# Block 0 of the expert queries made head by head on all 128 lanes

**Profile.** The page is one execution under the profiler, slowest core; times in us unless marked ns, Lnnn a source line. Parts: engine busy times, 40 slices in busy tenths (PEclk is TensorE's granted clock), DMA queues, the critical chain, the costliest instruction groups (busy, mean ns, idle before and its releaser), DMA issues.

```text
span 765.4 us, 6742 instructions; the slowest of 8 cores (761.6 to 765.4 us)
## 1 busy us (share of the span) xinstructions
PE 564.0 (74%) x2642; PEld 304.4 (40%) x2642; DVE 357.0 (47%) x592; ACT 142.1 (19%) x187; POOL 195.2 (26%) x163
## 2 busy tenths in 40 slices
PE   5999999999999999997951265544555555556565
PEld 4875666777787869534420011101111011111111
DVE  3985675343134432454399994343333433333101
ACT  4846463331224211011200000000000000000101
POOL 0110011000000000003355748643445434433000
PEclk9999999999999999998985597668565766555899
DMA  8997666989787679997999999999999999999995
GB/s 262 341 336 257 212 192 202 319 278 294 241 289 221 221 239 338 338 340 259 318 338 345 336 331 337 337 340 344 328 341 343 337 338 335 336 345 343 322 341 205
DMA packets 32722, 231.85 MB, mean 303 GB/s; under 512 B 3681, under 2 KB 3825, under 8 KB 5041
## 3 DMA queue, kind: packets, MB, share of 16 engines
q0 software_dynamic: 19152, 137.37, 53.1%
q1 hardware_dynamic: 13250, 93.61, 37.6%
q10 hardware_dynamic: 288, 0.43, 0.2%
HBM read 230.87 MB, written 0.52 MB: 302 GB/s over the span
## 4 chain that ended last, share of the span: by engine, by line
PE 48%; DVE 18%; another core or an unknown queue 16%; DMA 11%; issue 4%; ACT 2%; POOL 1%; DVEq 0%; SPq 0%; POOLq 0%; ACTq 0%
PE psum L796 8%; DMA late<-peer_u,vbuf 6%; DVE late L1607 5%; DVE ring L1607 5%; PE psum L1157 5%; PE psum L736 3%; PE psum L818 3%; PE psum L768 3%; DMA ring<-peer_v,vbuf 3%; PE psum L738 3%; PE psum L737 3%; PE psum L769 3%; PE psum L770 3%; DVE ring_more L1607 3%
## 5 line engine op out<-in xcount | busy, mean ns | idle before, releaser
L1157 PE MATMUL psum<-ring,late 128*64 128x512 f32 x328 | 122.3, 891 | 121.8 <-DMA ring<-peer_v,vbuf 83.7
L1157 PEld LDWEIGHTS psum<-ring,late 128*64 128x64 f32 x328 | 27.0, 182 | 217.6 <-DMA ring<-peer_v,vbuf 132.6
L1607 DVE SCALAR_TENSOR_TENSOR late<-late 128x2048 f32<-128x2048 f32 x27 | 61.7, 2290 | 69.7 <-DMA late<-peer_u,vbuf 69.7
L491 POOL DMA_INDIRECT ring<-peer_v,vbuf x41 | 70.1, 1710 | 89.4 <-PE psum L1157 60.3
L1178 DVE TENSOR_TENSOR w_parts<-ring,w_parts 128x2048 fp32r<-128x2048 f32 x23 | 52.7, 2292 | 56.9 <-ACT w_parts L503 56.8
L1607 DVE SCALAR_TENSOR_TENSOR ring<-ring,late 128x2048 f32<-128x2048 f32 x23 | 52.6, 2293 | 51.4 <-DMA ring<-peer_u,vbuf 51.4
L1157 PE MATMUL psum<-ring_more,late 128*64 128x512 f32 x112 | 38.2, 819 | 26.9 <-DMA ring_more<-peer_v,vbuf 26.9
L697 ACT ACTIVATE vbuf<-vbuf 128x16 f32<-128x16 f32 x4 | 0.9, 216 | 288.8 <-DVE late L1607 263.1
L503 ACT CAST w_parts<-ring 128x2048 fp32r<-128x2048 f32 x24 | 45.6, 1900 | 42.7 <-PE psum L753 17.7
L736 PE MATMUL psum<-act,w_parts 128*128 128x512 f32 (+1 forms) x128 | 49.2, 384 | 0.0
L738 PE MATMUL psum<-act,w_parts 128*128 128x512 f32 (+1 forms) x128 | 46.5, 364 | 0.0
(11 more groups left out here) (249 smaller groups left out, 907.9 us busy)
## 6 DMA issues: line engine op xcount, KB each, us to landing
ring<-weights SPq DMA_DIRECT2D x68, 1024.0 KB, 10.9
late<-weights SPq DMA_DIRECT2D x7, 1024.0 KB, 12.1
ring<-x_tok SPq DMA_DIRECT2D x4, 1024.0 KB, 9.8
ring_more<-weights SPq DMA_DIRECT2D x4, 1024.0 KB, 17.1
ring<-x_t SPq DMA_DIRECT2D x3, 1024.0 KB, 18.6
ring<-weights SPq DMA_DIRECT2D x2, 512.0 KB, 9.0
ring<-gate_w SPq DMA_DIRECT2D x1, 1024.0 KB, 26.4
late<-sub_keys POOLq DMA_DIRECT2D x1, 1024.0 KB, 11.9
```

The costliest lines, as they stand in the source:

```text
L491: pool.indirect_dma_start(buffer(n), None, peer_u if what == "u" else peer_v, bass.IndirectOffsetOnAxis(experts[:, r:r + 1], 0)).then_inc( ...
L1157: last = nc.tensor.matmul(psum[OWN * e:OWN * (e + 1), H_BANKS[i]], spread[:, b % 2, k], v_rows[:, BLOCK * c:BLOCK * (c + 1)], start=False, ...
L1607: nc.vector.scalar_tensor_tensor(out=row, in0=row, scalar=1.0, in1=n2, op0=ALU.mult, op1=ALU.mult, accum_out=dots[:, r:r + 1]).then_inc(s_ ...
```

**Timings so far.**

| what | us |
|---|---|
| three timed runs | 771.23, 821.42, 773.96 (median 773.96) |
| the profiled execution | 767.1 |
| span of its slowest core (core 0) | 765.4 |
| span of core 5 | 764.4 |
| spans of all cores | 761.6 to 765.4 |

**Task.**

```python
q = einsum('td,de->te', x, w_q).reshape(T, 8, 2, 128)       # x is the normed h
s = einsum('thcd,hckd->thck', q, sub_keys)                   # 128 keys on each of two sides
sc, si = top_k(s, 16)
cand = (sc[:, :, 0, :, None] + sc[:, :, 1, None, :]).reshape(T, 8, 256)
top_sc, top_ci = top_k(cand, 16)
experts = i1 * 128 + i2                                      # i1, i2: si picked by top_ci
gates = softmax(top_sc)
a = gelu(einsum('td,thkd->thk', x, expert_u[experts]))
out = einsum('thk,thkd->td', gates * a, expert_v[experts])
```

**Modification.** Block 0's two heads are made one after the other. Tiles `M_Q` and `M_Q+1` now hold the 256 columns of head 0 (8 features each), `M_Q+2` and `M_Q+3` those of head 1; `first_queries` makes 8 matmuls of 256 columns of each. ScalarE copies 256 columns instead of 512; TensorE folds head 0 (`turn_first(0)`) in the middle of tile `M_Q+2` and scores it (`first_scores(0)`) after that tile; head 1 follows after `M_Q+3`. Each head's scores are made on both lane halves, so that all 128 lanes route the same head. There are now five routes: 0 and 1 for the heads 0 and 1, 2 to 4 for blocks 1 to 3. Of the 8 ranks that half a route finds, lanes 0 to 63 write the first four and lanes 64 to 127 the other four into four columns of `experts`, so that a gather still brings 128 rows. Half a route of these two frees 4 gathers instead of 8. Expert numbers and gates of routes 0 and 1 take two or four small instructions instead of one. ScalarE makes the exponentials of routes 0 and 1 ahead of `n2` and ahead of the rows of block 1. VectorE does routes 0 and 1, dots 0 to 3, route 2, dots 4 to 7, route 3, dots 8 to 15, `spread`, route 4. Tile `M_Q+8` waits until route 1 has copied its scores.

```diff
-EARLY_DOTS = 4
+FIRST_FEATURES = ((0, 1, 2, 3, 8, 9, 10, 11), (4, 5, 6, 7, 12, 13, 14, 15))
+FIRST_BANKS, FOLD_BANKS, SCORE_BANKS = (2, 7), (4, 6), (5, 2, 5, 5, 5)
+EARLY_DOTS = (4, 8)
...
-                pool.wait_ge(s_experts, r // EIGHT + 1)
+                pool.wait_ge(s_experts, r // 4 + 1 if r < TOPK else r // EIGHT + 3)
...
-            for m in range(M_Q, NTILES):
-                for b in range(HEAD_BLOCKS):
+            eng.wait_ge(s_turned, len(OWN_JOBS) + 2)
+            for e in range(2):
+                c, to = slice(256 * e, 256 * (e + 1)), slice(P * e, P * (e + 1))
+                eng.wait_ge(s_tile_done, M_Q + 2 * e + 2)
+                nc.scalar.copy(rows[:, c], psum[:, FIRST_BANKS[e], c]).then_inc(s_q_rows, 1)
+                eng.wait_ge(s_q_turned, e + 1)
+                nc.scalar.copy(q_t[:, to], psum[:, FOLD_BANKS[e], to]).then_inc(s_q_t, 1)
+            root(r2, s_n2_inverse, 1, s_n2_rms)
+            eng.wait_ge(s_n2_rms, 1)
+            top_exps(0)
+            for j in range(4):
+                eng.wait_ge(s_n2_turned, j + 1)
+                nc.scalar.activation(n2[:, BLOCK * j:BLOCK * (j + 1)], psum[:, N2_BANKS[j]], ACT.Copy, scale=r2).then_inc(s_n2, 1)
+            top_exps(1)
+            for m in range(M_Q + QUARTER, NTILES):
+                for b in range(1, HEAD_BLOCKS):
                     if m == M_Q + 4 * b + LAST:
                         eng.wait_ge(s_tile_done, m + 1)
-                        eng.wait_ge(s_q_turned, b) if b else eng.wait_ge(s_turned, len(OWN_JOBS) + 2)
+                        eng.wait_ge(s_q_turned, b + 1)
                         nc.scalar.copy(rows[:, :], psum[:, bank_of(M_Q + 4 * b)]).then_inc(s_q_rows, 1)
-                        if 1 <= b < 3:
-                            top_exps(b - 1)
                     if m == TURN_Q[b]:
-                        eng.wait_ge(s_q_turned, b + 1)
-                        if b:
-                            eng.wait_ge(s_key_scores, b)
+                        eng.wait_ge(s_q_turned, b + 2)
+                        eng.wait_ge(s_key_scores, b + 1)
                         nc.scalar.copy(q_t, psum[:, 4, 0:256]).then_inc(s_q_t, 1)
-                    if m == KEY_Q[b] and b == 0:
-                        root(r2, s_n2_inverse, 1, s_n2_rms)
-                        eng.wait_ge(s_n2_rms, 1)
-                        for j in range(4):
-                            eng.wait_ge(s_n2_turned, j + 1)
-                            nc.scalar.activation(n2[:, BLOCK * j:BLOCK * (j + 1)], psum[:, N2_BANKS[j]], ACT.Copy, scale=r2).then_inc(s_n2, 1)
             for b in range(HEAD_BLOCKS):
-                if b < 2:
-                    top_exps(2 + b)
+                if b == 0:
+                    top_exps(2)
+                    top_exps(3)
+                elif b == 1:
+                    top_exps(4)
...
-                elif M_Q <= m < M_Q + QUARTER:
-                    pe.wait_ge(s_h_gain, m - M_Q + 1)
                 elif m > M_Q + 4 and (m - M_Q) % 4 == 0:
-                    pe.wait_ge(s_q_rows, (m - M_Q) // 4 - 1)
+                    pe.wait_ge(s_q_rows, (m - M_Q) // 4)
+                    if m == M_Q + 2 * QUARTER:
+                        pe.wait_ge(s_key_taken, 2)
...
+                elif M_Q <= m < M_Q + QUARTER:
+                    first_queries(m, m - M_Q)
...
+            def first_queries(m, t):
+
+                landed(pe, turn_of(m))
+                e, part = t // 2, t % 2
+                tile_in = buffer(turn_of(m)).rearrange("p (k c) -> p k c", c=256)
+                for n, k in enumerate(FIRST_FEATURES[part]):
+                    if e == 0 and n % 4 == 0:
+                        pe.wait_ge(s_h_gain, 2 * part + n // 4 + 1)
+                    if t == 2 and n == 4:
+                        turn_first(0)
+                    half = n % 2
+                    last = nc.tensor.matmul(psum[OWN * half:OWN * (half + 1), FIRST_BANKS[e], 256 * e:256 * (e + 1)], h_gain[:, k], tile_in[:, n],
+                                            start=(part == 0 and n < 2), stop=(part == 1 and n >= 6))
+                last.then_inc(s_tile_done, 1)
+
+            def turn_first(e):
+
+                pe.wait_ge(s_q_rows, e + 1)
+                for a in (2 * e, 2 * e + 1):
+                    last = nc.tensor.matmul(psum[:, FOLD_BANKS[e], OWN * a:OWN * (a + 1)], rows[:, P * a:P * (a + 1)], fold[:, 0:OWN], start=True, stop=True)
+                last.then_inc(s_q_turned, 1)
+
+            def first_scores(e):
+
+                pe.wait_ge(s_q_t, e + 1)
+                if e == 0:
+                    pe.wait_ge(s_late_tables, 16)
+                for c in range(2):
+                    to = 256 * e + NKEYS * c
+                    for half in range(2):
+                        last = nc.tensor.matmul(psum[OWN * half:OWN * (half + 1), SCORE_BANKS[e], to:to + NKEYS],
+                                                q_t[:, OWN * (2 * e + c):OWN * (2 * e + c + 1)], keys[:, 2 * e + c], start=True, stop=True)
+                last.then_inc(s_key_scores, 1)
...
-                for b in range(HEAD_BLOCKS):
+                if m == M_Q + 2:
+                    first_scores(0)
+                elif m == M_Q + LAST:
+                    turn_first(1)
+                    first_scores(1)
+                    pe.wait_ge(s_h_square, 2)
+                    across_halves(ss, s_square_folded)
...
+                if n >= 2:
+                    c8_out = slice(TOPK * (n - 1) + EIGHT * c, TOPK * (n - 1) + EIGHT * (c + 1))
+                    nc.vector.scalar_tensor_tensor(out=experts[:, c8_out], in0=sel[:, 0, c8], scalar=float(NKEYS), in1=sel[:, 1, c8],
+                                                   op0=ALU.mult, op1=ALU.add).then_inc(s_experts, 1)
+                else:
+                    for half in range(2):
+                        on, ranks, to = lanes_of(n, c, half)
+                        last = nc.vector.scalar_tensor_tensor(out=experts[on, to], in0=sel[on, 0, ranks], scalar=float(NKEYS), in1=sel[on, 1, ranks],
+                                                              op0=ALU.mult, op1=ALU.add)
+                        last.then_inc(s_experts, 1) if half else link.mark(last)
+
+            def lanes_of(n, c, half):
+
+                at, to = EIGHT * c + 4 * half, EIGHT * n + 4 * c
+                return slice(OWN * half, OWN * (half + 1)), slice(at, at + 4), slice(to, to + 4)
+
+            def route(n):
+
+                dve.wait_ge(s_key_scores, n + 1)
+                scores_of = psum[:, SCORE_BANKS[n], 256 * (n % 2):256 * (n % 2) + 256].rearrange("p (c k) -> p c k", c=2)
...
+                if n >= 2:
+                    nc.vector.tensor_scalar(gates[:, TOPK * (n - 1):TOPK * n], exp_of(n), tk_inv, None, ALU.mult).then_inc(s_gates, 1)
+                    return
+                for c in range(2):
+                    for half in range(2):
+                        on, ranks, to = lanes_of(n, c, half)
+                        last = nc.vector.tensor_scalar(gates[on, to], exp_of(n)[on, ranks], tk_inv[on], None, ALU.mult)
+                        last.then_inc(s_gates, 1) if c and half else link.mark(last)
...
-                    route(3)
+                    route(4)
                 for g, (what, r) in enumerate(GATHERS):
                     if what == "u" and r // TOPK == b:
-                        if r == EARLY_DOTS:
-                            route(2)
+                        if r in EARLY_DOTS:
+                            route(2 + EARLY_DOTS.index(r))
 
                         gathered(dve, g)
...
-                dve.wait_ge(s_gates, b + 1)
+                dve.wait_ge(s_gates, b + 2)
...
+    heads = w_q[:, :BLOCK].reshape(KD, P, 2, 2 * NKEYS)
+    for t in range(QUARTER):
+        tiles[M_Q + t] = heads[list(FIRST_FEATURES[t % 2]), :, t // 2].transpose(1, 0, 2).reshape(P, D)
```

More of the change, by code:

```diff
@@ L337, in layer, with exp_of @@
         small = tk(9)[:, 192:208]
+        def exp_of(n):
+            return tk(9)[:, 208:224] if n == 0 else top_exp[:, TOPK * (n - 1):TOPK * n]
         ss, r2, tk_neg, tk_sum, tk_inv = small[:, 0:2], small[:, 4:5], small[:, 5:6], small[:, 6:7], small[:, 7:8]
@@ L578, in exps, with top_exps @@
                 nc.scalar.activation(prob[a % 2], prob[a % 2], ACT.Exp, bias=negmax[:, a % 2:a % 2 + 1]).then_inc(s_probs, 1)
-            def top_exps(b):
-                eng.wait_ge(s_top, b + 1)
-                nc.scalar.activation(top_exp[:, TOPK * b:TOPK * (b + 1)], top, ACT.Exp, bias=tk_neg, scale=r2, accum_out=tk_sum).then_inc(s_top_exp, 1)
+            def top_exps(n):
+                eng.wait_ge(s_top, n + 1)
+                nc.scalar.activation(exp_of(n), top, ACT.Exp, bias=tk_neg, scale=r2, accum_out=tk_sum).then_inc(s_top_exp, 1)
             def squares(i):
@@ L1104, in _ @@
                 after(m)
-                for b in range(HEAD_BLOCKS):
+                if m == M_Q + 2:
[5 more added lines that the diff above has]
+                    across_halves(ss, s_square_folded)
```

(35 more changed lines are left out.)

13 lines of the change are left out of this document (5 added, 8 removed).

**Outcome.** Change in run time: -0.27%.

| | median us | runs |
|---|---|---|
| before | 772.17 | 13 |
| after | 770.05 | 13 |

The ratio is 0.9973, with a 95% interval of 0.9962 to 0.9984: 2.1 us less (1.2 to 2.9). The forecast was 3.2 us less. Some executions fall into a slower state (788 to 821 us) whatever the kernel, and the medians in this document count them, while the ratios leave them out.

The account below looks back on a forecast made before the run. The prediction took the DMA stream of gathers to bound the second half. Its one term, the first gather 3.2 us earlier, took 767.1 to 763.9 for the profiled execution, or 773.96 to a median of 770.8; range 765 to 777.

Parts of the forecast that it names:

- The bound: From 357 to 756 us DMA is 0.99 busy with gathers; only fewer bytes or an earlier unbroken stream shortens it.
- The chain, 3.2 us earlier: From query tiles through copy, fold, scores and half a route, the first gather issues at 350.3 instead of 353.52.
- What it is worth: Where weights end and gathers begin, 3.2 of core 0's 3.8 us hole are filled; the slowest core gains 3.2.
- The drain: TensorE's form change before the first scores: at most 0.38 us by the skill's rule, taken as nothing from the trace.
- (a): Four early gathers carry the stream to 365.5; route 0's second-half numbers come at 357.5: cover 8 us, cost nothing.
- (d): VectorE makes route 1 in idle time between 360 and 376; earlier dots are worth nothing while the stream is full.
- (b) Route 1: Route 1 ends at 370.1; its first half frees gathers 8 to 11 at 362.5, gather 8 being due at 378.
- (c) ScalarE: Block 1's rows, copied behind route 1's exponentials, have 0.6 us to spare; gather 11 is due at 384.6, cover 9 us.
- Nothing: Rival: descriptors start slowly beside the last weights, so the stream resumes as late as before; 773.8 median, chance 0.2.
- more: Rival: earlier `v` rounds also smooth the stream later on, winning more than the hole; -5.8, 768.2, chance 0.1.
- slower: Rival: TensorE stays at 1.2 GHz through tiles M_Q+5 to M_Q+15, freeing slots late; +6.5, 780.5, chance 0.05.
- It does not do what it says: Rival: first scores wait for something else, first gather at 352 or later, 1.5 us won; 772.5, chance 0.1.

Follow-up runs that it names:

- group 2: Four follow-up runs on one chip, among them the kernel before unaltered: 774.38 us, against 774.78 for the timed runs of before on that chip.
- the fold behind the tile: After, with head 0 folded behind tile M_Q+2 instead of in its middle: 771.74 us, 0.9951 of before; repeated on another chip, 771.26 us, 0.9985.
- the given rows: Kernel before, but the first four gathers read rows numbered from the gains, so they are issued early: 770.17 us, 0.9979 of before.
- after's third profile: The changed kernel unaltered, run again on one chip beside the kernel before: 770.58 us, 0.9974 of before.
- groups 1 and 3: Two sets of four follow-up runs, each on one chip beside timed runs of before: 772.18 us in the first, 771.83 us in the other.

**Why the prediction was right, and where it was off.**

- *The bound.* Right. The share is 0.99 from 400 to 700 us in every profile, and a microsecond of idle DMA time is worth 0.9 to 1.2 us, upwards (5.1 to 5.9 us for 5.7, 5.6 to 6.0 for 6.2) and downwards (1.6 to 2.2 for about 1.8). Each idle time is from one profile, so the slope is no sharper than this.
- *The chain, 3.2 us earlier.* Right: 10.80 us from the first query tile to the first gather against 10.84 worked out, 3.26 less than before. The sign named for it, 350.0 to 350.8 on core 0, was missed by 0.04, as these tiles began 0.6 us later than in the profile of before.
- *What it is worth.* This step failed, in its size. It took the hole from one execution, 3.8 us on core 0 and 2.45 on core 5. That execution was 5 us faster than the median, its weights had come at 340 GB/s and were through early, and so its hole (3.3 us on the mean of the cores) was nearly twice that of the one near the median. There it is 1.5 to 2.4 us by core (1.8 on the mean), less than the 3.2 us by which the gathers come earlier; so it is closed whole, and 1.8, not 3.2, is what there was. The prediction said that the gain is the smaller of the two, and put the wrong number for the second. That 1.8 is the usual hole rests on one profile and on the gains that agree with it. In group 2, where before had 4.0, the fold behind the tile left 1.4 idle: 2.6 less, and it is 3.0 us faster by the medians (3.8 by the ratio). That a larger hole gives a larger gain fits the mechanism, though that profile of before was no usual one.
- *The time itself.* That 770.8 was forecast and 770.05 measured is in part luck. The forecast started from 773.96, the median of three runs, where thirteen gave 772.17: 1.8 too high. The gain was 1.1 too large, and the two misses partly cancel. A gain of 2.1 lies at the near edge of the forecast's own case, -2 to -4.5.
- *The drain.* By the Trainium skill, *TensorEngine Tiling (Array Packing)*, Key Properties, a change of tiling mode drains the engine. The prediction weighed that at 0.38 us for one change and then took nothing, since it saw no gap in the rows; they show 0.11 us on the way into the fold and 0.15 on the way out. So there is a cost, which a look for gaps does not show, and it is less than one record.
- *(a) and (d), covers.* Right: the numbers of the second half of route 0 came at 357.25 against 357.5, the share from 357 to 420 us is 0.99 on every core, and VectorE bore 9.6 us more. The sign that was named, a window under 0.9, is of no use at 1 us: before has such windows too, one to five on every core.
- *(b) Route 1.* It ended 4 us late, its dots starting at 373.98 in place of 370. The table load (1.28 us) had no place in the working, and the four gate instructions of each of the two routes take 1.00 to 1.26 us in place of about 0.3 (together 1.7 us more on this core), and its query tiles began 0.4 us later: 3.4 of the 4 us. None of it mattered.
- *(c) ScalarE.* "0.6 us to spare" was wrong: TensorE waited 3.9 us, since it was through with turning `n2` earlier than before and ScalarE was later. That was so in spite of the wait of 2.78 us before tile `M_Q+8`, which had no term in the working. Gather 11 came at 378 to 382 against 384.6: the cover of 9 us shrank to 3 to 6, and held. The sign that was named for it, rows copied by 371.5, failed with it.
- *Rivals.* "Nothing" falls with the interval, "more" with the given rows, "slower" with the covers: where 1.2 GHz was granted for part of this stage (a mean of 0.72 from 375 to 385 us on core 4 of after's third profile), gather 17 was still issued by 396.15, 7 us ahead of its limit. "It does not do what it says" falls with the first gather, which is before 352 on all cores of the first profile of after.

No version tried beats after beyond the uncertainty. With the hole closed, only the rate and the bytes remain in this part of the kernel.

**What to carry to other kernels.**

Where one resource is busy to the end, ask how long it is idle at the start of that stretch: that idle time, and not the work removed ahead of it, is the gain, and it can be checked by giving the first transfers made-up addresses. A hole between two streams is a difference of two times that vary by microseconds from execution to execution; size it from several profiles, or from one near the median. A profile faster than the median by more than the expected gain is the wrong one to read a small hole from. And a forecast of a time needs a base of more than three runs as much as it needs the right gain.

**What the runs showed of the hardware.**

- The rate of the same stream of gathers goes by chip or execution: 335 or 336 GB/s in all eight profiles of groups 1 and 3, 337 to 339 in group 2, whatever the hole. The first profile of before had 338 and that of after 334. Whether it is the chip or the execution is not settled. 1% of rate is 4 us here, twice what the change brings.
- ScalarE's table load for the exponential, which follows a square root, stood right ahead of the instruction that needs it and behind that one's wait: it ran at 358.14, after 6.5 us in which the engine had waited, and so 1.28 us of it lay on the path that this wait opened.
- A change of TensorE between records that write half of the lanes (128*64) and records that write all (128*128) cost 0.11 us one way and 0.15 the other, by the starts of the records.
- Gate instructions on 64 lanes and 4 columns, chained by no wait, take 0.25 to 0.31 us each (four in 1.00 to 1.26 us), beside 0.23 to 0.43 for the single one of 128 lanes and 16 columns in before.
